# First mixer of a streaming encoder: transfers on another queue, three groups of small products moved, and the output projection's chunks in another order

### What is the reference?

```python
hn = rms_norm(h, norms[i, 1])
zq, zk, zv, zu = split_cols(hn @ ev_w_in[j], EV_WIDTHS)          # 512, 128, 128, 256 columns
o_a = sliding_window_sink_attention(zq, zk, zv, a_sinks[j])      # 8 heads of 64, chunks of 64
o_b = s5_mixer(zu, ...)                                          # 16 groups of 16 channels
h = h + jnp.concatenate([o_a, o_b], axis=-1) @ ev_w_out[j]       # 768 x 1024

def s5_mixer(u, ...):
    # per group: 64 complex states, s[t] = a * s[t-1] + b u[t]
    y = einsum(s_re, c_re) - einsum(s_im, c_im) + d_skip * u
    y = gelu(y)
    return y * sigmoid(y @ w_glu)
```

### What was edited?

- The eight placing transfers go from ScalarE's queue to SyncE's, behind the loads of the output projection's chunks.
- TensorE does the taps ahead of `scores(0)`; ScalarE copies them ahead of `exps(0)`. VectorE does `biggest(0)` and `recip(0)` later among the S5 operations.
- The state products are grouped: 16 with `intra`, then the wait for the states, 16 with `c_re`, 16 with `c_im`.
- The projections' weight splits come two chunks earlier on VectorE and ScalarE.
- The output projection goes (half, chunk) = (0,0) (0,1) (1,0) (1,1) (0,2) (1,2); the gates' products stand behind the second chunk and write banks 2 and 3.

```diff
+EV_OUT_ORDER = ((0, 0), (0, 1), (1, 0), (1, 1), (0, 2), (1, 2))
@@ down_dve
-                    dve.wait_ge(chunk_used, first + steps * (group + 1))
+                    dve.wait_ge(chunk_used, first + (ends[group] if ends else steps * (group + 1)))
@@ ev_in_dve
+            split_lo(dve, first, AHEAD)
+            split_lo(dve, first, AHEAD + 1)
+            reciprocal_root(dve, n)
             for j in range(EV_IN):
-                if j != 1:
-                    split_lo(dve, first, AHEAD + j)
-                if j == 0:
-                    split_lo(dve, first, AHEAD + 1)
-                    reciprocal_root(dve, n)
                 scale_tile(dve, n, first, j, j % 4, [(dsts[j], everything)])
+                if AHEAD + 2 + j < EV_IN + AHEAD:
+                    split_lo(dve, first, AHEAD + 2 + j)
@@ ev_dve
-            biggest(0)
             dve.wait_ge(s5["x_done"], 1)
...
-            recip(0)
+            biggest(0)
...
+            recip(0)
@@ sync
+            for j, (group, m) in enumerate(EV_OUT_ORDER):
+                load(STARTS[2] + j, STARTS[2] + group * (EV_OUT // 2) + m)
+            sp.wait_ge(tab_zero, 1)
+            sp.wait_ge(tab_taps, 1)
+            flat = placed[:].rearrange("p g s q -> p g (s q)")
+            for s in range(S5_L):
+                sp.dma_start(flat[s::S5_L, :, s * S5_P:],
+                             taps[:, :, 0:(S5_L - s) * S5_P]).then_inc(tab_moved, 16)
@@ ev_act
+            s5_taps_act(act)
             exps(0)
-            s5_taps_act(act)
@@ ev_pe
+            s5_taps_pe(pe)
             scores(0)
-            s5_taps_pe(pe)
...
-            pe.wait_ge(s5["state_ready"], 2)
             pe.wait_ge(tab_zero, 2)
             for g in range(S5_G):
-                j, rows = g // 2, slice(S5_N * (g % 2), S5_N * (g % 2) + S5_N)
-                dst = ps[:, 6 + g % 2, j * S5_C:(j + 1) * S5_C]
-                pe.matmul(dst, intra[:, S5_J * (g % 2) + j], u_grp[:, g], start=True, stop=False)
-                pe.matmul(dst, c_re[rows, j].rearrange("p q s -> p (q s)"), s_re[rows, j, 0:S5_C],
-                          start=False, stop=False)
-                last = pe.matmul(dst, c_im[rows, j].rearrange("p q s -> p (q s)"),
-                                 s_im[rows, j, 0:S5_C], start=False, stop=True)
+                j = g // 2
+                pe.matmul(ps[:, 6 + g % 2, j * S5_C:(j + 1) * S5_C],
+                          intra[:, S5_J * (g % 2) + j], u_grp[:, g], start=(j == 0), stop=False,
+                          skip_group_check=True)
+            pe.wait_ge(s5["state_ready"], 2)
+            for part, (c, state) in enumerate(((c_re, s_re), (c_im, s_im))):
+                for g in range(S5_G):
+                    j, rows = g // 2, slice(S5_N * (g % 2), S5_N * (g % 2) + S5_N)
+                    last = pe.matmul(ps[:, 6 + g % 2, j * S5_C:(j + 1) * S5_C],
+                                     c[rows, j].rearrange("p q s -> p (q s)"),
+                                     state[rows, j, 0:S5_C], start=False, stop=(part == 1),
+                                     skip_group_check=True)
@@ tensor
-            down_pe(pe, STARTS[2], EV_OUT // 2, ev_ready)
+            ev_out_pe(pe, STARTS[2])
+        def ev_out_pe(pe, first):
+            pe.wait_ge(ev["lo"], NQ)
+            for j, (group, m) in enumerate(EV_OUT_ORDER):
+                if j == 2:
+                    gates_pe(pe)
+                if j == 4:
+                    pe.wait_ge(s5["lo_ready"], S5_T)
+                down_chunk(pe, first, j, group, m == 0, m == EV_OUT // 2 - 1,
+                           rhs(act_hi, m), rhs(act_lo, m), before=gates_read if j == 2 else None)
```

More of the change, by code:

```diff
@@ L376, in ffn_up_dve, with down_dve @@
                 two_tiles(i)
-        def down_dve(dve, n, first, steps, q, scale, after=None, beside=()):
+        def down_dve(dve, n, first, steps, q, scale, after=None, beside=(), ends=None):
             def update(k):
@@ L402, in down_dve @@
                 split_lo(dve, first, AHEAD + j)
+            if ends:
+                split_lo(dve, first, AHEAD + steps)
             for j in range(steps):
-                split_lo(dve, first, AHEAD + steps + j)
+                if not ends:
+                    split_lo(dve, first, AHEAD + steps + j)
+                elif j < steps - 1:
+                    split_lo(dve, first, AHEAD + steps + 1 + j)
                 if j < GROUP:
@@ L936, in _ @@
             ev_dve(dve)
-            down_dve(dve, 2, STARTS[2], EV_OUT // 2, 1, 1.0)
+            down_dve(dve, 2, STARTS[2], EV_OUT // 2, 1, 1.0, ends=(EV_OUT - 1, EV_OUT))
             ffn_up_dve(dve, 1, 2, STARTS[3])
@@ L968, in _, with load, load_turns @@
                     sp.dma_start(sc[:, SINKS], A["sinks"]).then_inc(param_loaded, 16)
-            turns = CHUNKS // SLOTS
[L970 to L977, removed]
+            def load(place, chunk):
+                sp.wait_ge(split_ready, place - SLOTS + 1)
+                sp.dma_start(raw[:, place % SLOTS], A["weights"][chunk])\
+                  .then_inc(raw_loaded[place % SLOTS], 16)
+            def load_turns(begin, end):
+                with sp.Fori(begin, end, 1) as i:
+                    for slot in range(SLOTS):
+                        sp.wait_ge(split_ready, i * SLOTS + (slot - SLOTS + 1))
+                        sp.dma_start(raw[:, slot], A["weights"][bass.ds(i * SLOTS + slot, 1)]
+                                     .rearrange("a p b f -> (a p) b f"))\
+                          .then_inc(raw_loaded[slot], 16)
+            load_turns(1, STARTS[2] // SLOTS)
+            for place in range(STARTS[2] // SLOTS * SLOTS, STARTS[2]):
+                load(place, place)
+            for j, (group, m) in enumerate(EV_OUT_ORDER):
[6 more added lines that the diff above has]
+                             taps[:, :, 0:(S5_L - s) * S5_P]).then_inc(tab_moved, 16)
+            turns = CHUNKS // SLOTS
+            load_turns(STARTS[3] // SLOTS, turns)
+            for place in range(turns * SLOTS, CHUNKS):
+                load(place, place)
             rows = out.rearrange("(k p) t -> p k t", p=P)
@@ L1163, in ffn_up_act, with down_act @@
                 two_tiles(i)
-        def down_act(act, n, first, steps, after=None):
+        def down_act(act, n, first, steps, after=None, early=0):
             loops = steps // 4
@@ L1176, in down_act @@
                 split_hi(act, first, AHEAD + j)
+            for j in range(early):
+                split_hi(act, first, AHEAD + steps + j)
             for j in range(steps):
-                split_hi(act, first, AHEAD + steps + j)
+                if j + early < steps:
+                    split_hi(act, first, AHEAD + steps + early + j)
                 if j < GROUP and n < NORMS - 1:
@@ L1222, in s5_taps_act @@
                            ACT.Copy).then_inc(tab_taps, 1)
[L1223 to L1228, removed]
         def ev_in_act(act, n, first):
+            split_hi(act, first, AHEAD)
+            split_hi(act, first, AHEAD + 1)
+            root(act, n)
             for j in range(EV_IN):
[L1232 to L1236, removed]
+                if AHEAD + 2 + j < EV_IN + AHEAD:
+                    split_hi(act, first, AHEAD + 2 + j)
                 if j in (2, 3):
@@ L1315, in ev_act @@
                     act.wait_ge(y_moved, 32)
-                act.activation(glu[:, t], ps[:, t], ACT.Sigmoid).then_inc(s5["gate_ready"], 1)
+                act.activation(glu[:, t], ps[:, 2 + t], ACT.Sigmoid).then_inc(s5["gate_ready"], 1)
             for t in range(S5_T):
@@ L1414, in _ @@
             ev_act(act)
-            down_act(act, 2, STARTS[2], EV_OUT // 2)
+            down_act(act, 2, STARTS[2], EV_OUT // 2, early=1)
             ffn_up_act(act, 1, 2, STARTS[3])
@@ L1444, in in_chunk, with down_chunk @@
             last.then_inc(chunk_used, 1)
-        def down_chunk(pe, first, j, group, start, stop_, rhs_hi, rhs_lo, i=0, whole=True):
+        def down_chunk(pe, first, j, group, start, stop_, rhs_hi, rhs_lo, i=0, whole=True,
+                       before=None):
             slot = slot_of(first, j)
@@ L1450, in down_chunk @@
             for d in range(GROUP):
+                if before:
+                    before(d)
                 for row in range(2):
@@ L1512, in down_pe, with rhs, gates_read @@
                     m += 1
+        def ev_out_pe(pe, first):
+            def rhs(a, m):
+                return lambda row: a[:, (m * 2 + row) * T:(m * 2 + row + 1) * T]
+            def gates_read(d):
+                if d == 2:
+                    pe.wait_ge(s5["gate_ready"], S5_T)
+            pe.wait_ge(ev["lo"], NQ)
[6 more added lines that the diff above has]
+                           rhs(act_hi, m), rhs(act_lo, m), before=gates_read if j == 2 else None)
         def ffn_pe(pe, f, n, first):
@@ L1635, in ev_pe @@
             pe.wait_ge(u_moved, 32)
+            pe.wait_ge(tab_act, 5)
             for part, w in enumerate((w_re, w_im)):
@@ L1682, in gates_pe @@
```

(2 more changed lines are left out.)

### Where does the old version spend its time?

One profiled execution on the slowest core, in us unless ns is written; L12 is line 12 of the kernel. 1 busy time (PEld: TensorE's weight loads), 2 busy tenths in 40 slices (PEclk: granted clock), 3 DMA queues, 4 the chain that ended last, 5 costly groups with the idle time before them and its releaser, 6 DMA issues.

```text
span 2110.8 us, 24410 instructions
## 1 busy us (share of the span) xinstructions
PE 2011.2 (95%) x8890; PEld 1606.8 (76%) x8890; DVE 1049.8 (50%) x1636; ACT 629.0 (30%) x925; POOL 312.8 (15%) x286
## 2 busy tenths in 40 slices
PE   5999999888999999999999999998699999999996
PEld 4888888766788888887888888885455888888884
DVE  6544425861554443346544433455974454443345
ACT  3323222213432222223322222224424333232222
POOL 4000001531400000124000001300334400000124
PEclk9999999985999999999999999999858999999998
DMA  3332232220232323322223232221000232323321
GB/s 131 109 99 87 102 100 100 85 64 23 74 106 81 108 89 110 108 82 90 98 81 109 89 110 92 105 102 39 1 1 15 85 100 99 99 88 112 100 79 50
DMA packets 56731, 179.60 MB, mean 85 GB/s; under 512 B 12144, under 2 KB 12144, under 8 KB 56656
## 3 DMA queue, kind: packets, MB, share of 16 engines
q1 hardware_dynamic: 49120, 173.10, 24.1%
q10 hardware_dynamic: 6624, 2.69, 0.6%
q0 software_dynamic: 928, 3.02, 0.4%
HBM read 175.04 MB, written 3.15 MB: 84 GB/s over the span
## 4 chain that ended last, share of the span: by engine, by line
PE 88%; DVE 9%; issue 1%; ACT 1%; POOL 1%; ACTq 0%; DMA 0%; DVEq 0%; POOLq 0%
PE ps L1442 53%; PE ps L1454 25%; PE ps L1744 2%; PE ps L1780 1%; PE ps L1538 1%; PE ps L1757 1%; DVE w_lo L305 1%; DVE x_lo L330 1%; DVE sm L853 1%; DVE rstd L336 1%; DVE work L828 1%; DVE m_b L518 1%; POOL sm L1076 1%; DVE stat L826 0%; PE ps L1660 0%
## 5 line engine op out<-in xcount | busy, mean ns | idle before, releaser
L1442 PE MATMUL ps<-x_hi,w_hi 128*128 128x512 f32 x1728 | 682.7, 395 | 33.9 <-DVE x_lo L330 26.3
L1442 PE MATMUL ps<-x_lo,w_hi 128*128 128x512 f32 x1728 | 677.0, 392 | 0.0
L1442 PE MATMUL ps<-x_hi,w_lo 128*128 128x512 f32 x1728 | 676.7, 392 | 0.0
L305 DVE TENSOR_TENSOR w_lo<-raw,w_hi 128x1024 fp32r<-128x1024 f32 x322 | 410.2, 1289 | 466.2 <-ACT w_hi L297 460.4
L297 ACT ACTIVATE w_hi<-raw 128x1024 fp32r<-128x1024 f32 x322 | 332.4, 1050 | 379.6 <-PE ps L1454 317.5
L1442 PEld LDWEIGHTS ps<-x_hi,w_hi 128*128 128x128 f32 x1728 | 327.1, 189 | 110.3 <-issue 33.6
L1442 PEld LDWEIGHTS ps<-x_lo,w_hi 128*128 128x128 f32 x1728 | 327.3, 189 | 69.7 <-issue 2.2
L1442 PEld LDWEIGHTS ps<-x_hi,w_lo 128*128 128x128 f32 x1728 | 327.1, 189 | 68.6
L1454 PE MATMUL ps<-act_hi,w_hi 128*128 (+1 forms) x816 | 319.3, 391 | 2.8 <-DVE act_lo L684 1.4
L1454 PE MATMUL ps<-act_lo,w_hi 128*128 (+1 forms) x816 | 318.6, 390 | 0.0
L1454 PE MATMUL ps<-act_hi,w_lo 128*128 (+1 forms) x816 | 318.4, 390 | 0.0
(11 more groups left out here) (319 smaller groups left out, 1367.9 us busy)
## 6 DMA issues: line engine op xcount, KB each, us to landing
raw<-in_weights SPq DMA_DIRECT2D x322, 512.0 KB, 3.2
h<-in_xT SPq DMA_DIRECT2D x4, 512.0 KB, 7.0
out<-result SPq DMA_DIRECT2D x4, 512.0 KB, 3.0
p_raw<-in_pT POOLq DMA_DIRECT2D x2, 512.0 KB, 4.0
scratch_u<-u_sc ACTq DMA_DIRECT2D x1, 512.0 KB, 2.8
u_grp<-scratch_u ACTq DMA_DIRECT2D x1, 512.0 KB, 4.3
scratch_y<-y_grp ACTq DMA_DIRECT2D x2, 256.0 KB, 3.0
y_ch<-scratch_y ACTq DMA_DIRECT2D x1, 512.0 KB, 3.7
```

Of the source, the lines that this page charges most:

```text
L305: dve.tensor_tensor(w_lo[:, slot], raw[:, slot], w_hi[:, slot].bitcast(F32), SUB)\
L1442: last = pe.matmul(ps[:, bank], w[:, slot, k], x[:, k], start=(k == 0 and part == 0), stop=(k == KD - 1 and part == 2))
```

### What were the times without the change?

| what | value |
|---|---|
| time, median of 3 (lowest to highest) | 2108.75 us (2105.59 to 2109.89) |
| span of the profiled execution | 2110.8 us |
| PE, PEld, DVE, ACT, POOL busy | 95%, 76%, 50%, 30%, 15% |
| chain that ended last | PE 88%, DVE 9% |
| first mixer, projections (399.8 to 448.4 us) | PE busy 41.18 of 48.60 us, clock 0.89 |
| input products, scores, taps (448.4 to 466.8 us) | clock 0.81, then 0.62 |
| to the state products (466.8 to 481.8 us) | PE busy 7.36 of 15.00 us, clock 0.66 |
| state products to the end of attention (481.8 to 530.5 us) | 26.60 us, then 22.10 us |
| output projection's first chunk (530.5 to 539.0 us) | clock 0.64 |

### Faster or slower?

New time over old: 1.0033, so close to no change.

The changed kernel takes 2115.39 us (2113.44 to 2119.0, 7 runs) against 2108.89 us (2105.59 to 2111.96, 7 runs): ratio 1.0033, 95% interval 1.0023 to 1.0042. It is slower by 6.5 us.

What follows compares the result with a forecast made beforehand. In the first mixer TensorE was taken as the chain, held 26.6 us at half clock by the state products. Minus 12.5, minus 2, plus 1 and plus 2 gave about minus 11.5 us: 2097 us, range 2088 to 2105.

Steps and rivals of the forecast that it cites:

- The state products: First mixer, TensorE: 48 grouped products at half clock take 12 to 19 us, likeliest 14, saving 12 or 13 us.
- The products start 2 us sooner: First mixer: taps, placing transfers and the copy of intra start earlier, so the state products start some 2 us sooner.
- The projections lose 1 us by two more splits: Input projections: two more splits, 1.3 us each, delay TensorE's turn; the chunk behind may start at half clock: plus 1 us.
- The 22 us behind the products stay: First mixer, behind the state products: the 22 us of work there stay unchanged.
- The projection's order costs 2 us: Output projection: both halves end in the last two chunks, so the squares' product waits about 2 us for GpSimd.
- The shift of the first tile: Output projection: the first updated tile comes about 11 us later against the end.
- GpSimd's eight tiles: Squares behind the output projection: 1.46 and 1.58 us for a tile, some 22 us for eight.
- The way to a slower time that the prediction named: Separated products save only 4 us; lower projection clock and the squares' late sum cost 10: 2115 us; slower had chance 0.04.
- the lower end: State products: 0.25 us for a product at half clock, if the two halves of the rows overlap.

### Why was the prediction wrong?

**The measured outcome and its cause.** The kernel became 6.5 us slower because the output projection's new order costs more than the grouped products earn. With the old order put back and all else kept, the kernel took 2100.94 us against 2109.79 us before, a gain of 8.9 us; with the new order alone in the kernel before, it took 2122.19 us. Two waits of TensorE carry it. From the projection's start to the embedding stage the changed kernel took 13.9 us more than before; 4.3 us of wait and 2.6 us of half clock for the third chunk's weights, 3.8 us of wait and 1.6 us of lower clock for the sum of squares, and 1.2 us of wait for `x_lo`, the rest of the rounded activations that VectorE prepares, are 13.5 us of it.

- *The third chunk's weights.* The gates' products moved from behind the first chunk to behind the second. ScalarE and VectorE run sigmoid, product and split of the S5 output first and split the third chunk's weights only then, since each runs its program in order. Before, the second chunk, whose weights were split ahead of the mixer, stood between the gates and the third chunk and covered this. Now TensorE stands still for 4.3 us behind the gates, and the next 54 products take 14.86 us where 54 at the pace of before (27.21 us for 120) take 12.2 us, as the granted clock is 0.50 behind the wait. With the gates behind the first chunk and nothing else altered, the kernel took 2107.64 us, 7.8 us less. The trace of that kernel is 8.2 us shorter from the projection's start to the embedding stage: 4.3 us of wait, 2.6 us of half clock, and 1.3 us in the first two chunks (14.04 us against 7.29 and 5.44 us). This 1.3 us lies ahead of the gates, where half clock lasted longer (0.50 from 520.1 to 524.5 us, against 0.62 from 520.9 to 525.3 us in the other kernel); the kernel before took 14.0 us for the same two chunks (8.58 and 5.44 us), and no run shows what sets it.
- *The sum of squares.* Both halves of the outputs end in the last two chunks, so GpSimd gets its first tile late, 8.6 us ahead of the projection's end instead of 18.5 us. Its eight tiles take 25.3 us, and in the kernel before there was no slack: TensorE took the sum 0.06 us after it was ready. Now TensorE waits 3.8 us for it. With only the order of chunks undone beyond the gates' place, the kernel took 2100.94 us instead of 2107.64 us, 6.7 us less. Moving the squares' product one chunk later took that wait away but made a 2.3 us wait for a weight split in its place; against a control with the old order and the same move, the order's cost fell from 7.0 to 1.6 us in the traces and from 6.7 to 3.5 us by the medians, so the share of the squares' wait is known only roughly, 3 to 5 us.

**Step by step.**

- *The state products: 12 to 19 us, likeliest 14, if they no longer alternate between 128 and 64 weight rows.* The size was right: 14.1 us against 26.6 us at the same half clock. With the products put back to three per group alone, the block was 26.6 us again and the kernel took 2125.99 us. The cause that was named covers a part only. The step from `c_re` to `c_im` changed no number of rows before, and it fell from 0.48 to 0.22 us, 4.2 us over 16 groups. Before, these two products used the same half of the rows and added into the same place in PSUM; now neighbours alternate both the half and the bank. Which of these it is, and what the changes of row number cost by themselves, no run separates. The Trainium skill, TensorEngine Tiling (Array Packing), section Key Properties, says that changing the tiling mode drains the engine and that different tiles can load and multiply in parallel. The trace is in line with both and proves neither: the 64-row products, which alternate between the halves of the rows, take 0.22 us each, the 128-row ones 0.44 us, and 48 in the new order take half the time.
- *The products start 2 us sooner.* Wrong: 482.9 us instead of 481.7 us, and 83.7 us instead of 80.0 us behind the root ahead of the mixer. Issuing the eight transfers took SyncE from 461.5 to 468.5 us, but the copy of `intra` started only at 480.9 us. VectorE does it behind the scans, which stand behind the first maximum of the scores, and the taps had moved the end of these scores from 459 to 468.6 us: VectorE was idle for 12.25 us until then.
- *The projections lose 1 us by two more splits.* Too small: from the root to TensorE's turn it took 40.0 us instead of 39.3 us. The turn and the chunk behind it then took 10.0 us up to VectorE's scaling, instead of 7.4 us. TensorE stood still until 439.2 us, and the granted clock was 0.50 from 439.2 to 444.4 us. Together that is 3.3 us.
- *The 22 us behind the products stay.* 23.1 us.
- *The projection's order costs 2 us, by the squares' product waiting for GpSimd.* This is the step that failed. From the projection's start to the embedding stage the changed kernel took 413.7 us instead of 399.8 us: 13.9 us. The shift of the first tile was read about rightly (11 us forecast, 9.9 us measured). GpSimd's eight tiles were put at 22 us; the two durations given beside that, 1.46 and 1.58 us, make 24.3 us, and the trace has 25.3 us. So the wait was sized at 2 us and was 3.8 us, and the 1.6 us of lower clock behind it was left out. The larger wait, for the third chunk's weights, was not seen at all: the prediction weighed the order on TensorE and GpSimd and did not ask what the gates' new place does to the engines that split weights.

Term by term, forecast and measured in the traces: state products -12.5 and -12.5 us; start of the products with the projections ahead of it -1 and +3.7 us; the work behind the products 0 and +1.0 us; the projection's order +2 and +13.9 us. The sums are -11.5 and +6.1 us.

The way to a slower time that the prediction named had the squares' late sum and a lower clock in it, but its condition, products that save only 4 us, did not come about. That its time, 2115 us, is the measured one is luck.

A wait of TensorE costs more than its length here because half clock follows. Behind the 4.3 us wait the granted clock was 0.50 from 541.9 to 546.0 us; in the same window of the kernel with the old order it was 1.00. The Trainium skill, TensorE: Matmul & The Clock Gate, section Part 1, says that the throttled state is the default and activity releases it; the trace agrees in that half clock follows the standstill and the granted clock is 0.94 from 546 to 552 us and 1.00 behind, under steady matmuls. Half clock shows in the count: 10 matmuls started in those 4.1 us against 20.

What stays open: in the profiled run the first feed-forward stage ended 2.5 us earlier than before and the second mixer took 2.9 us longer, both in code that the change does not touch. They nearly cancel. In the second mixer VectorE stood still for 2.15 us at one instruction with no releaser in the trace (start 1531.6 us). A gap of the same size is in the profile of the new order alone and of the old order with the later product, and not in the five others. It follows neither the order nor the grouping, and its cause was not tested.

### What carries over to other kernels?

Group small matmuls by the number of weight rows and, with 64 rows, alternate the halves: the two together halved this block at an unchanged clock (26.6 to 14.1 us); what each gives alone was not measured. Before a product whose result starts a chain on other engines is moved, list what those engines do for the main stream behind that chain, in their program order; a chunk already prepared is cover, and it should stand behind the product, not ahead of it. When outputs are finished later, count back from the next statistic that needs them all, at the pace of the slowest engine, and add half clock behind each wait.

### What was not expected of the hardware?

The 64-row fp32 products ran at 0.22 us each at half clock, half of the 0.44 us of the 128-row ones and below the 0.25 us taken as the lower end, with the same 128 weight columns and 64 moving columns in both. And a short wait was enough for half clock: with the squares' product one chunk later, TensorE had run at a granted clock of 1.00, stood still for 2.3 us, and then ran at 0.50 for the next 3.2 us. In the control with the old order, the same wait was followed by 0.73 over 3.2 us.
